# Turns of probabilities in halves of 64 queries, and copies shared between ScalarE and VectorE

**Trace summary.** The page is one execution under the profiler, slowest core; times in us unless marked ns, Lnnn a source line. Parts: engine busy times, 40 slices in busy tenths (PEclk is TensorE's granted clock), DMA queues, the critical chain, the costliest instruction groups (busy, mean ns, idle before and its releaser), DMA issues.

```text
span 2249.8 us, 38646 instructions
## 1 busy us (share of the span) xinstructions
PE 2227.7 (99%) x14986; PEld 2151.0 (96%) x14986; DVE 1171.7 (52%) x2164; ACT 665.6 (30%) x1208; POOL 555.3 (25%) x422
## 2 busy tenths in 40 slices
PE   8999999999999999999999999999999999999999
PEld 8997679999999999999999997999999999999999
DVE  7455671655445455454575247166544455454554
ACT  6314881512221122211253226142221122221121
POOL 0003544322221122211252222432221122211221
PEclk9999999999999999999999999999999999999999
DMA  5223001111111111110111120111111111110112
GB/s 184 84 98 144 9 14 47 38 48 57 56 40 36 45 47 56 55 38 28 47 51 52 48 103 32 47 38 57 57 47 37 37 47 56 56 37 28 47 56 91
DMA packets 39303, 123.39 MB, mean 55 GB/s; under 512 B 5328, under 2 KB 13488, under 8 KB 38416
## 3 DMA queue, kind: packets, MB, share of 16 engines
q1 hardware_dynamic: 36384, 113.25, 15.6%
q10 hardware_dynamic: 2832, 8.94, 1.0%
HBM read 115.57 MB, written 8.63 MB: 55 GB/s over the span
## 4 chain that ended last, share of the span: by engine, by line
PE 95%; DVE 2%; issue 1%; ACT 1%; POOL 0%; DMA 0%; SPq 0%; DVEq 0%; ACTq 0%; POOLq 0%
PE ps L630 29%; PE ps L631 29%; PE ps L632 29%; PE ps L999 1%; PE ps L956 1%; PE ps L980 1%; DVE h_lo L1696 1%; PE ps L805 1%; ACT s_exp L1394 1%; PE ps L925 1%; PE ps L760 0%; PE ps L928 0%; PE ps L793 0%; PE ps L775 0%; PE ps L672 0%
## 5 line engine op out<-in xcount | busy, mean ns | idle before, releaser
L630 PE MATMUL ps<-h_hi,w_hi 128*128 128x352 f32 x3120 | 1013.4, 325 | 9.4 <-DVE h_lo L1696 9.2
L631 PE MATMUL ps<-h_lo,w_hi 128*128 128x352 f32 x3120 | 1001.5, 321 | 0.0
L632 PE MATMUL ps<-h_hi,w_lo 128*128 128x352 f32 x3120 | 1001.1, 321 | 0.0
L482 POOL TENSOR_TENSOR w_lo<-raw,w_hi 128x1024 fp32r<-128x1024 f32 x118 | 298.3, 2528 | 1497.4 <-ACT w_hi L1186 1497.4
L630 PEld LDWEIGHTS ps<-h_hi,w_hi 128*128 128x128 f32 x3120 | 586.2, 188 | 20.8 <-issue 13.0
L631 PEld LDWEIGHTS ps<-h_lo,w_hi 128*128 128x128 f32 x3120 | 587.4, 188 | 0.7
L632 PEld LDWEIGHTS ps<-h_hi,w_lo 128*128 128x128 f32 x3120 | 585.9, 188 | 0.0
L2113 DVE TENSOR_TENSOR x<-x,ps 128x352 f32<-128x352 f32 x528 | 270.9, 520 | 170.6 <-PE ps L632 169.8
L630 PE MATMUL ps<-g_hi,d_hi 128*128 128x352 f32 x1056 | 340.2, 322 | 0.0
L631 PE MATMUL ps<-g_lo,d_hi 128*128 128x352 f32 x1056 | 339.9, 322 | 0.0
L632 PE MATMUL ps<-g_hi,d_lo 128*128 128x352 f32 x1056 | 339.7, 322 | 0.0
(11 more groups left out here) (202 smaller groups left out, 1709.9 us busy)
## 6 DMA issues: line engine op xcount, KB each, us to landing
raw<-in_w SPq DMA_DIRECT2D x181, 512.0 KB, 3.5
s_mk<-in_s_mk SPq DMA_DIRECT2D x2, 2048.0 KB, 10.1
s_mv<-in_s_mv SPq DMA_DIRECT2D x2, 2048.0 KB, 14.6
out_y<-x ACTq DMA_DIRECT2D x7, 528.0 KB
x<-in_x_t SPq DMA_DIRECT2D x2, 1408.0 KB, 11.8
mem_x<-in_mem_t SPq DMA_DIRECT2D x1, 1024.0 KB, 8.1
s_k<-in_s_k SPq DMA_DIRECT2D x2, 512.0 KB, 4.1
s_v<-in_s_v SPq DMA_DIRECT2D x1, 1024.0 KB, 16.8
```

Source lines behind the costliest of these rows:

```text
L482: pool.tensor_tensor(lo, raw[:, slot], hi.bitcast(F32), ALU.subtract).then_inc(prepped, 1)
L630: pe.matmul(out, a, hi_x(k), start=(first and n == 0), stop=False)
L631: pe.matmul(out, a, lo_x(k), start=False, stop=False)
L632: ins = pe.matmul(out, b, hi_x(k), start=False, stop=(last and n == len(ks) - 1))
```

**Starting point.**

- median of 3 runs: 2251.85 us (2251.72 to 2254.11)
- the profiled execution's own time: 2251.74 us
- its span in the trace: 2249.8 us
- TensorE busy: 2227.7 us, 99% of the span
- VectorE busy: 1171.7 us, 52%
- ScalarE busy: 665.6 us, 30%
- GpSimd busy: 555.3 us, 25%
- granted clock of TensorE: 0.999 of full speed
- chain that ended last: TensorE 95%, VectorE 2%, ScalarE 1%, issue 1%

**Computes.**

```python
def memory_attention(q, mk, mv):          # both layers, 4 heads of 64, 256 memory tokens
    s = jnp.einsum('nthd,nmhd->nhtm', q, mk) * HEAD_DIM ** -0.5
    p = jax.nn.softmax(s, axis=-1)
    o = jnp.einsum('nhtm,nmhd->nthd', p, mv)

# layer 0: blocks of 128 queries against 256 keys (the block before and its own)
s = jnp.einsum('...qhgd,...khd->...hgqk', qg, k) * hd ** -0.5 - slopes * dist
m = jnp.maximum(jnp.max(s, axis=-1), sink)
e = jnp.exp(s - m)
p = e / (jnp.sum(e, axis=-1) + jnp.exp(sink - m))
o = jnp.einsum('...hgqk,...khd->...qhgd', p, v)
```

**Modification.** A turn is now made in halves of 64 queries. Each transpose of 128x128 becomes two, of the upper and of the lower 64 rows of the item's probabilities, on two row tiles of the array (partitions 0 to 63 and 64 to 127), by the matching 64x64 quarter of the identity. The first halves go into bank 4, the second halves into bank 5, for both items of a pair: the even item in columns 0 to 255, the odd one in 256 to 511. So each bank belongs to a pair, and turn(even) waits until both copies of the pair before are done.

`split` names the memory pairs in which the copies are shared: items 2 to 15 in layer 0, all 16 in layer 1, 15 pairs. There ScalarE copies bank 4 for both items in one instruction of 512 columns, and VectorE copies bank 5 in one of 512 (`take_odd`), which stands after the reciprocal of item 2it-1 and ahead of the maximum of item 2it+1. values(even) waits for both copies. In all other pairs ScalarE makes two copies as before, each of one item's 512 columns (256 in block 0) out of both banks. ScalarE's first copy of a pair now waits for both turns. All copies write `p_t` in runs of 64 columns, so that its layout stays the same, and `values` multiplies the same tiles as before. Transfers and GpSimd's queue are as they were.

```diff
+def split(layer, n):
+    return 2 * (1 - layer) <= n < 16
+def by_vector(layer, n):
+    return n % 2 == 1 and split(layer, n)
+def copies(layer, n, vector):
+    return sum(by_vector(layer, e) == vector for e in range(n))
 ...
                 def turn(n):
                     kind, q, b = item(l, n)
                     pe.wait_ge(m["normed"], n + 1)
-                    if n < 2 and l == 0:
-                        pe.wait_ge(m["turned_taken"], n + 1)
+                    if n == 0 and l == 0:
+                        pe.wait_ge(m["turned_taken"], 2)
 ...
-                    if n >= 2:
-                        pe.wait_ge(m["pturned_taken"], n - 1)
+                    if n >= 2 and n % 2 == 0:
+                        pe.wait_ge(m["pturned_taken"], copies(l, n, False))
+                        if copies(l, n, True):
+                            pe.wait_ge(m["pturned_odd"], copies(l, n, True))
                     for kc in range(1 if kind == "swa" and b == 0 else 0, 2):
                         for half in range(2):
-                            at = (kc * 2 + half) * P
-                            mm = pe.transpose(ps[:, 4 + n % 2, at:at + P], se[:, n % RING, half, kc * P:(kc + 1) * P],
-                                              ident[:, :])
+                            at = (n % 2) * 256 + (kc * 2 + half) * 64
+                            for part in range(2):
+                                rows = slice(64 * part, 64 * part + 64)
+                                mm = pe.transpose(ps[:, 4 + part, at:at + 64],
+                                                  se[rows, n % RING, half, kc * P:(kc + 1) * P], ident[rows, rows])
                     mm.then_inc(m["pturned"], 1)
 
                 def values(n):
                     kind, q, b = item(l, n)
-                    pe.wait_ge(m["pturned_taken"], n + 1)
+                    if split(l, n):
+                        if n % 2 == 0:
+                            pe.wait_ge(m["pturned_taken"], copies(l, n + 2, False))
+                            pe.wait_ge(m["pturned_odd"], copies(l, n + 2, True))
+                    else:
+                        pe.wait_ge(m["pturned_taken"], copies(l, n + 1, False))
 ...
                 def take(n):
                     kind, q, b = item(l, n)
-                    w0 = 2 * P if kind == "swa" and b == 0 else 0
+                    b0 = 2 if kind == "swa" and b == 0 else 0
 ...
-                    act.wait_ge(m["pturned"], n + 1)
+                    if n % 2 == 0:
+                        act.wait_ge(m["pturned"], n + 2)
                     if n >= 2:
                         act.wait_ge(m["pv"], n // 2)
-                    scopy(pt[:, n % 2, w0:4 * P], ps[:, 4 + n % 2, w0:4 * P]).then_inc(m["pturned_taken"], 1)
+                    if split(l, n):
+                        if n % 2 == 0:
+                            scopy(pt[:, :, :].rearrange("p i (b r k) -> p i b r k", r=2, k=64)[:, :, :, 0, :]
+                                  .rearrange("p i b k -> p (i b) k"), ps[:, 4, :].rearrange("p (b k) -> p b k", k=64)) \
+                                .then_inc(m["pturned_taken"], 1)
+                        return
+                    at = (n % 2) * 256
+                    scopy(pt[:, n % 2, b0 * P:4 * P].rearrange("p (b r k) -> p r b k", r=2, k=64),
+                          ps[:, 4:6, at + 64 * b0:at + 256].rearrange("p r (b k) -> p r b k", k=64)) \
+                        .then_inc(m["pturned_taken"], 1)
 ...
+                def take_odd(n):
+
+                    if not by_vector(l, n):
+                        return
+                    dve.wait_ge(m["pturned"], n + 1)
+                    if n >= 2:
+                        dve.wait_ge(m["pv"], n // 2)
+                    dve.tensor_copy((p_t if l == 0 else p_t1)[:, :, :].rearrange("p i (b r k) -> p i b r k", r=2, k=64)
+                                    [:, :, :, 1, :].rearrange("p i b k -> p (i b) k"),
+                                    ps[:, 5, :].rearrange("p (b k) -> p b k", k=64)).then_inc(m["pturned_odd"], 1)
 ...
                         top(2 * it)
                     if 1 <= it <= M:
                         scale(2 * it - 1)
+                    if 2 <= it < M + 2:
+                        take_odd(2 * (it - 2) + 1)
                     if it < M and (l == 0 or it > 0):
                         top(2 * it + 1)
```

More of the change, by code:

```diff
@@ L391, in hybrid_step @@
                      "s_keys", "scored", "bias_made", "sink_put", "ready", "exped", "recip",
-                     "normed", "pturned", "pturned_taken", "pv", "o_taken", "o_cut", "o_done", "gate_in", "masked",
+                     "normed", "pturned", "pturned_taken", "pturned_odd", "pv", "o_taken", "o_cut", "o_done", "gate_in", "masked",
                      "gate_turned", "gate_taken", "gate_mixed", "gate_biased", "gate_mult", "gelud", "z_sq_added")
```

**After the run.** The edit hardly moved the run time (+0.2%).

The changed kernel takes 2255.94 us, median of 20 runs, against 2251.4 of the kernel before: a ratio of 1.002, 95% interval 1.0014 to 1.0026, so 3.2 to 5.9 us slower. (One of the 20 runs of the kernel before took 10476.73 us; it isn't in the ratio.) The forecast was 2253.6 and its range 2249.8 to 2261.5. Its sign held and its size was too small.

A forecast was written before the change was run, and what follows sets the result against it. TensorE and ScalarE were both taken as full in the window pairs, with VectorE's copy holding the memory pairs. Memory pairs +2.9 and window pairs -1.0 made +1.9 us on 2251.74: forecast 2253.6, range 2249.8 to 2261.5.

The forecast's parts named there:

- The turn's price: TensorE's turn of a full pair: eight rounds of .06 us and .14 make .62, a gain of .40.
- the four late pairs: Split memory pairs where VectorE carries other work: values .34, 1.19, .40 and .68 us later, together 2.6.
- plain memory pairs give nothing: Split memory pairs: values wait for VectorE's copy, so the .40 us gain is gone and .02 lost.
- The first rival: TensorE's turn gets no shorter, half loads costing as much as full: 1.00 us a turn, total 2261.5; chance .20.
- The second: Memory pairs: VectorE's copy is off the path, values .24 us earlier in 15 pairs, total 2247.1; chance .05.
- dearer copies: Third rival: copies from two banks on ScalarE +1.9, VectorE's at .85 us +2.4, total 2257.9; chance .05.
- Window pairs: The 24 sliding-window pairs, held to ScalarE's pace: only its free time is gained, -1.0 us, between 0 and -2.2.
- little gain: Layer 0's memory pair that isn't split: keeps ScalarE's copies and gains little.
- the ten small pairs: Ten split memory pairs where values start .01 to .11 us later, .28 together.
- In four VectorE is late: Four split memory pairs where VectorE's other work delays its copy: 2.6 us together, 1.19 in the largest.
- What is late next is VectorE's chain: Split memory pairs: scores, maximum, reciprocal, copy on VectorE set when values start; no shorter turn changes it.
- the 15.4 us of TensorE's work: Most the change can give: 34 full pairs at .40 us and six at .30 off TensorE's turns.

**Why the prediction came out as it did.**

**What held.** The turn's price (.62 forecast, .66 measured), row tiles beside each other, two-bank copies at no extra cost, VectorE's copy (.69, .67; TensorE then started .11 later and not .05), the place and the size of the four late pairs (1.19 forecast at pair 4, 1.20 measured; 5 to 7 and layer 1 within .1), and that plain memory pairs give nothing. The first rival is refuted by the turn of .66. The second is refuted by the copy made twice. Of dearer copies there is no trace. The pace of .108 a round on which the first rival rests is not there either: sixteen half transposes take .71 us by the timeline and eight take .46, so four rounds cost .25, .06 each.

**What was mis-sized.** Window pairs gave .7 and not 1.0. The forecast took the .56 us that ScalarE had free in 50 us to be spread over the pairs and to go. Of it .32 was a single gap, at 274.42, which is gone, and .4 of the .7 comes there, between 270 and 283 us. Where window pairs follow each other undisturbed nearly nothing came: over eight pairs ScalarE's copies stood 2.92 apart before (284.58 to 307.90) and stand 2.91 apart now (288.64 to 311.88), and over 50 us it still has .53 free. Memory pair 0, which keeps ScalarE's copies, was booked at "little gain" and lost .3 in every profile. ScalarE's first copy waits for both turns there and begins at 203.72 and not 202.89 as in the second profile of before (.38 of that is the later start); behind it the exponentials are late, and TensorE waits 1.50 us for them instead of 1.00. With it pairs 0 to 3 cost .75 and not .4. Together the forecast's +1.9 becomes +2.6. Two sums of the prediction are slightly off, and nothing hangs on them: by the trace the ten small pairs make .37 and not .28, and the first rival's +10 is 2261.7 and not 2261.5.

**The step that was missing.** "In four VectorE is late" priced each wait at its length. At pair 4 it was added to 1.10 us that TensorE waited already, and in three of four profiles the clock fell behind it: 1.4 to 1.6 us more. That the long idle time brings the fall is likely and not shown: it came in three of five executions with 2.68 us, in two of three with the 2.18 us of the turns ahead of the scores, in neither of two with 1.10. The chances of a fall elsewhere may have moved as well. At the gate of layer 1 it fell in both profiles of before and in two of four of after; without it that row is some 1.5 us lower (first against second, third against fourth), in after's favour. The third and fourth are .4 to .5 lower there besides, for which no cause was found. At memory pair 0, behind the wait of 1.50 us, it fell in four of the twelve profiles with half turns (all copies on ScalarE, pair 4 not split, the copy made twice, window pairs split), in none of before and none of the changed kernel. And the meeting of VectorE and GpSimd at the feed-forward cost .9 in three of four. From 2.6 these three lead to the profiles' 3.3 to 4.1, and the median's 4.5 (3.2 to 5.9) lies just above; what the last few tenths are is open.

**A step that was right with too narrow a reason.** "What is late next is VectorE's chain" is true of the change as it stands. But the two runs that removed the chain gained at most a few tenths a pair, because behind it the loop exponentials, reciprocal, normalising, turn closes almost at the same time. No order of the copies that was tried brought the 15.4 us of TensorE's work.

The Trainium skill's page "TensorEngine Tiling (Array Packing)", section "Performance Considerations", says of tiling that it speeds up TensorE but not the emptying of PSUM, and to use both ScalarE and VectorE for that. The first half is what happened here: the turn went from 1.02 to .66 us, a copy from 593 to 592 ns. The second did not hold: ScalarE alone took 2252.32, both 2256.08 on one chip. The Trainium skill's page "TensorE: Matmul & The Clock Gate", section "Part 1: The HAM clock gate", says that an idle TensorE is set back to 1.2 GHz, and that the number of matmuls that run at the low clock varies between runs of one kernel. The four profiles agree in both, three falls and one without behind the same 2.68 us; but in the first the fall came some 1.3 us after TensorE had resumed, not while it stood idle.

**What to carry to other kernels.**

Before a copy is handed to an idle engine, read what stands ahead of it in that engine's queue and when that can end; work shared between two engines is finished when the later one is, and behind the wait that goes the next loop may close within tenths. Look for the one place where the receiving engine is late already, since there the wait adds to one that exists. Price a long idle time of TensorE at more than its length when TensorE is busy throughout behind it. Take several profiles, and compare runs at the same granted clock, before a difference of 1 to 2 us is given a cause.

**What the runs showed of the hardware.**

- Half transposes of float32 on two row tiles run beside each other: sixteen in .66 us, where eight full ones take 1.02. A round of two costs .06 us, a full one .11.
- After TensorE was busy .55 of 3.20 us, its clock fell to 1.2 GHz about 1.3 us later in the first profile, while it was at work; with the same wait it fell in three of five executions; the 32 matmuls behind that took 3.4 us instead of 1.93.
- Between identical executions the clock falls or not at several such places, 1.4 to 1.6 us each. Runs of one kernel spread over some 5 us (2253.28 to 2258.5), and they sort by their mean granted clock: 2253.28 at 1.000 (1 run), 2254.29 to 2255.63 at .999 (7), 2255.89 to 2258.5 at .998 (12).
